# Turning normalised tiles in pairs in a decoder layer's two inner LayerNorms

### Which function is being tuned?

```python
x = layer_norm(ALPHA * x + 0.5 * swiglu_ffn(x, ffn1...), ln1_g, ln1_b)      # LayerNorm 1
u = x @ w_in + b_in
q, k, v, conv_in = split(u)
mixed = concat([attention(q, k, v, sinks), conv_module(conv_in)]) @ w_out + b_out
x = layer_norm(ALPHA * x + mixed, ln2_g, ln2_b)                             # LayerNorm 2
x = layer_norm(ALPHA * x + 0.5 * swiglu_ffn(x, ffn2...), ln3_g, ln3_b)
```

### Which lines change?

LayerNorm 1 turns the tiles (0, 1), (2, 3), (4, 5) as pairs and 6, 7 and 8 singly; LayerNorm 2 turns (0, 1), (2, 3), (4, 5) as pairs and 6 and 7 singly. A pair's turn is 32 transposes into banks 4 to 7, issued behind the matmuls of tile 2, 4 or 6; tile 6's turn is issued behind the matmuls of the last tile. An end of a pair has 256 columns; ScalarE has seven of them and VectorE nine, in two parts that stand after the statistics of two successive tiles. A turn waits for all ends of the turn before it and for the last normalised tile of its own. The single turns keep banks 6 and 7 and eight ends on each engine.

```diff
-LAG = 2
+TURNS = {"1": [(0, 1), (2, 3), (4, 5), (6,), (7,), (8,)], "2": [(0, 1), (2, 3), (4, 5), (6,), (7,)]}
+NACT = {1: 8, 2: 7}
+def turn_of(ln, n):
+    return [u for u, tiles in enumerate(TURNS[ln]) if n in tiles][0]
+def turn_after(ln, n):
+    last = 8 if ln == "1" else 7
+    return 3 if n == last else n // 2 - 1 if n % 2 == 0 and n >= 2 else None
+def ended(ln, u):
+    na = sum(NACT[len(tiles)] for tiles in TURNS[ln][:u + 1])
+    return na, KC * (u + 1) - na
+def ends(ln, u, part):
+    na = NACT[len(TURNS[ln][u])]
+    if len(TURNS[ln][u]) == 1:
+        return range(0, na), range(na, KC)
+    return (range(0, 4), range(na, 12)) if part == 0 else (range(4, na), range(12, KC))
...
+def pe_turn(e, m, ln, u):
+    tiles = TURNS[ln][u]
+    if u == 0:
+        if ln == "1":
+            e.wait_ge(m.sem("idb"), 16)
+    else:
+        na, nd = ended(ln, u - 1)
+        e.wait_ge(m.sem("act_xb" + ln), na)
+        e.wait_ge(m.sem("dve_xb" + ln), nd)
+    e.wait_ge(m.sem("act_tn" + ln), tiles[-1] + 1)
+    for k in range(KC):
+        for n in tiles:
+            mm = e.transpose(m.turned(tiles, k, n), m.tn[:, n % 2, k * 128:(k + 1) * 128], m.idb[:, 0:128])
+        if k in (7, KC - 1):
+            mm.then_inc(m.sem("pe_tr" + ln), 1)
...
 # act_tn
-        e.wait_ge(m.sem("pe_tr" + ln), 2 * (n - 1))
+        e.wait_ge(m.sem("pe_tr" + ln), 2 * turn_of(ln, n - 2) + 2)
...
 # act_xb, and dve_xb in the same way with ends(...)[1]
+    tiles = TURNS[ln][u]
+    t0 = (tiles[0] if ln == "1" else tiles[0] + 1) * 128
-    for k in range(8):
-        e.activation(m.xb[:, k, i * 128:(i + 1) * 128], m.psb[0][:, k * 128:(k + 1) * 128], AF.Identity,
+    for k in ends(ln, u, part)[0]:
+        e.activation(m.xb[:, k, t0:t0 + 128 * len(tiles)], m.turned(tiles, k), AF.Identity,
...
+def ln_ends(ln, n):
+    out = [(n // 2 - 1, n % 2)] if 2 <= n < 8 and n // 2 - 1 < 3 else []
+    if turn_after(ln, n) == 3:
+        out.append((3, 0))
+    return out
...
 # act_program, LayerNorm 1; LayerNorm 2 and VectorE's loops in the same way
     for n in range(9):
         act_std(e, m, "1", n, 3 * n + 1)
-        if n >= LAG:
-            act_xb(e, m, "1", n - LAG)
+        for u, part in ln_ends("1", n):
+            act_xb(e, m, "1", u, part)
         act_tn(e, m, "1", n)
...
 # pe_ffn; the output projection in the same way with "2" and i - 1
-                if f == 1 and dq == 3 and tile >= LAG:
-                    pe_turn(e, m, "1", tile - LAG)
+                if f == 1 and dq == 3 and turn_after("1", tile) is not None:
+                    pe_turn(e, m, "1", turn_after("1", tile))
...
+        def turned(tiles, k, n=None):
+            if len(tiles) == 2:
+                bank, at, size = 4 + k // 4, k % 4 * 256, 256
+            else:
+                bank, at, size = 6 + k // 8, k % 8 * 128, 128
```

More of the change, by code:

```diff
@@ L181, in pe_tiles_normal @@
 def pe_tiles_normal(e, m, ln, n):
[L183 to L194, removed]
-        for k in range(8):
-            mm = e.transpose(m.psb[b][:, k * 128:(k + 1) * 128],
-                             m.tn[:, n % 2, (8 * b + k) * 128:(8 * b + k + 1) * 128], m.idb[:, 0:128])
-        mm.then_inc(m.sem("pe_tr" + ln), 1)
+    na, nd = ended(ln, turn_of(ln, n - 1))
+    e.wait_ge(m.sem("act_xb" + ln), na)
[7 more added lines that the diff above has]
+        na, nd = ended(ln, u - 1)
+        e.wait_ge(m.sem("act_xb" + ln), na)
+        e.wait_ge(m.sem("dve_xb" + ln), nd)
+    e.wait_ge(m.sem("act_tn" + ln), tiles[-1] + 1)
[4 more added lines that the diff above has]
+            mm.then_inc(m.sem("pe_tr" + ln), 1)
 def pe_pair(e, m, f, i):
@@ L322, in pe_program @@
     pe_ffn(e, m, 1)
-    pe_turn(e, m, "1", 7)
+    pe_turn(e, m, "1", 4)
     it = -3
@@ L339, in pe_program @@
         if j == 1:
-            pe_turn(e, m, "1", 8)
+            pe_turn(e, m, "1", 5)
         if j == 17:
@@ L450, in pe_program @@
         half(j, 0, KC).then_inc(m.sem("pe_out"), 1)
-        if dq == 3 and i - 1 >= LAG:
-            pe_turn(e, m, "2", i - 1 - LAG)
-    pe_turn(e, m, "2", 6)
+        if dq == 3 and turn_after("2", i - 1) is not None:
+            pe_turn(e, m, "2", turn_after("2", i - 1))
     e.wait_ge(m.sem("dve_o"), 30)
     pe_pair(e, m, 2, 0)
-    pe_turn(e, m, "2", 7)
+    pe_turn(e, m, "2", 4)
     e.wait_ge(m.sem("dve_o"), 32)
@@ L475, in act_tn, with act_xb @@
     if n >= 2:
-        e.wait_ge(m.sem("pe_tr" + ln), 2 * (n - 1))
+        e.wait_ge(m.sem("pe_tr" + ln), 2 * turn_of(ln, n - 2) + 2)
     e.activation(m.tn[:, n % 2, :], m.r[:, i, :], AF.Identity, bias=m.st[:, i, 3:4],
                  scale=m.st[:, i, 2:3]).then_inc(m.sem("act_tn" + ln), 1)
-def act_xb(e, m, ln, n):
-    i = n if ln == "1" else n + 1
+def act_xb(e, m, ln, u, part=0):
+    tiles = TURNS[ln][u]
+    t0 = (tiles[0] if ln == "1" else tiles[0] + 1) * 128
     gc, bc = (C_LN1G, C_LN1B) if ln == "1" else (C_LN2G, C_LN2B)
-    e.wait_ge(m.sem("pe_tr" + ln), 2 * n + 1)
-    for k in range(8):
-        e.activation(m.xb[:, k, i * 128:(i + 1) * 128], m.psb[0][:, k * 128:(k + 1) * 128], AF.Identity,
+    e.wait_ge(m.sem("pe_tr" + ln), 2 * u + 1)
+    for k in ends(ln, u, part)[0]:
+        e.activation(m.xb[:, k, t0:t0 + 128 * len(tiles)], m.turned(tiles, k), AF.Identity,
                      bias=m.cst[:, bc + k:bc + k + 1],
                      scale=m.cst[:, gc + k:gc + k + 1]).then_inc(m.sem("act_xb" + ln), 1)
+def ln_ends(ln, n):
[3 more added lines that the diff above has]
+    return out
 def act_silu(e, m, f, i):
@@ L572, in act_program @@
         act_std(e, m, "1", n, 3 * n + 1)
-        if n >= LAG:
-            act_xb(e, m, "1", n - LAG)
+        for u, part in ln_ends("1", n):
+            act_xb(e, m, "1", u, part)
         act_tn(e, m, "1", n)
-    act_xb(e, m, "1", 7)
+    act_xb(e, m, "1", 4)
     it = -3
@@ L580, in act_program @@
         if j == 1:
-            act_xb(e, m, "1", 8)
+            act_xb(e, m, "1", 5)
         if j >= 18 and j % 2 == 1:
@@ L614, in act_program @@
         act_std(e, m, "2", n + 1, 3 * n + 1)
-        if n >= LAG:
-            act_xb(e, m, "2", n - LAG)
+        for u, part in ln_ends("2", n):
+            act_xb(e, m, "2", u, part)
         act_tn(e, m, "2", n)
-    act_xb(e, m, "2", 6)
     for i in range(len(PAIRS[2])):
@@ L621, in act_program @@
         if i == 0:
-            act_xb(e, m, "2", 7)
+            act_xb(e, m, "2", 4)
     base = n_down(2, NFB - 1)
@@ L658, in dve_stats, with dve_xb @@
     e.scalar_tensor_tensor(s[:, 3:4], s[:, 0:1], -1.0, s[:, 2:3], ALU.mult, ALU.mult).then_inc(st, 1)
-def dve_xb(e, m, ln, n):
-    i = n if ln == "1" else n + 1
+def dve_xb(e, m, ln, u, part=0):
+    tiles = TURNS[ln][u]
+    t0 = (tiles[0] if ln == "1" else tiles[0] + 1) * 128
     gc, bc = (C_LN1G, C_LN1B) if ln == "1" else (C_LN2G, C_LN2B)
-    e.wait_ge(m.sem("pe_tr" + ln), 2 * n + 2)
-    for k in range(8, KC):
-        e.tensor_scalar(m.xb[:, k, i * 128:(i + 1) * 128], m.psb[1][:, (k - 8) * 128:(k - 7) * 128],
+    e.wait_ge(m.sem("pe_tr" + ln), 2 * u + 2)
+    for k in ends(ln, u, part)[1]:
+        e.tensor_scalar(m.xb[:, k, t0:t0 + 128 * len(tiles)], m.turned(tiles, k),
                         m.cst[:, gc + k:gc + k + 1], m.cst[:, bc + k:bc + k + 1], ALU.mult,
@@ L715, in dve_ffn @@
             if f == 2 and i == 0:
-                dve_xb(e, m, "2", 7)
+                dve_xb(e, m, "2", 4)
             if f == 2 and 2 <= i < 10:
@@ L741, in dve_last1 @@
             dve_stats(e, m, "1", i, i, pos + 1)
[L742 to L745, removed]
+            for u, part in ln_ends("1", i):
+                dve_xb(e, m, "1", u, part)
+    dve_xb(e, m, "1", 4)
+    dve_xb(e, m, "1", 5)
 def dve_last2(e, m):
@@ L930, in dve_program @@
             dve_stats(e, m, "2", i, i - 1, j + 1)
-            if i - 1 >= LAG:
-                dve_xb(e, m, "2", i - 1 - LAG)
-    dve_xb(e, m, "2", 6)
+            for u, part in ln_ends("2", i - 1):
+                dve_xb(e, m, "2", u, part)
     dve_ffn(e, m, 2)
@@ L1150, in build_program @@
         m.psb = [m.ps[6][:, :].bitcast(BF16), m.ps[7][:, :].bitcast(BF16)]
+        def turned(tiles, k, n=None):
[3 more added lines that the diff above has]
+                bank, at, size = 6 + k // 8, k % 8 * 128, 128
+            if n is not None:
+                at, size = at + 128 * tiles.index(n), 128
+            return m.ps[bank][:, :].bitcast(BF16)[:, at:at + size]
+        m.turned = turned
         sp_program(nc.sync, m)
```

### What did one profiled run look like?

How to read it: one execution, slowest core, us unless ns; L and a number is a source line. 1 busy time by engine, 2 the same in 40 slices (tenths; PEclk the granted TensorE clock), 3 DMA queues, 4 the chain that set the end, 5 groups by cost and what they waited for, 6 DMA issues and landing times.

```text
span 2463.9 us, 33445 instructions; the slowest of 8 cores (2457.7 to 2463.9 us)
## 1 busy us (share of the span) xinstructions
PE 2361.7 (96%) x13297; PEld 1218.4 (49%) x13297; DVE 736.2 (30%) x1287; ACT 425.0 (17%) x964; POOL 142.7 (6%) x267
## 2 busy tenths in 40 slices
PE   6999999999999999989996698999999999999997
PEld 3664566546654665456663244444444444444443
DVE  0112211221112111677664456522211211121128
ACT  0000000000000000355664316100000000000024
POOL 2100000000000000000000000000000000000000
PEclk9999999999999999999998899999999999999999
DMA  9973443334433445115333344573444344434522
GB/s 146 206 157 58 85 69 65 66 70 70 69 52 71 76 69 85 31 52 87 63 56 89 74 96 65 85 118 67 88 70 84 65 82 81 74 71 84 84 75 120
DMA packets 52952, 201.59 MB, mean 82 GB/s; under 512 B 6848, under 2 KB 13120, under 8 KB 45760
## 3 DMA queue, kind: packets, MB, share of 16 engines
q0 software_dynamic: 42480, 165.21, 40.4%
q1 hardware_dynamic: 10320, 34.25, 4.3%
HBM read 347.62 MB, written 8.39 MB: 144 GB/s over the span
## 4 chain that ended last, share of the span: by engine, by line
PE 89%; ACT 4%; DVE 3%; issue 2%; SPq 2%; DMA 1%; POOL 0%; DVEq 0%; ACTq 0%; POOLq 0%
PE ps L177 58%; PE ps L230 25%; PE ps L404 3%; SPq L1031 2%; DMA xb<-xin 1%; ACT area L519 1%; PE ps L387 1%; ACT xb L487 1%; ACT area L477 0%; DVE xb L921 0%; ACT area L527 0%; DVE xb L667 0%; DVE r L697 0%; DVE xb L918 0%; PE ps L291 0%
## 5 line engine op out<-in xcount | busy, mean ns | idle before, releaser
L177 PE MATMUL ps<-xb,wring 128*128 128x384 bf16 (+3 forms) x8240 | 1488.1, 343 | 1.2 <-DMA wring<-wst 1.2
L177 PEld LDWEIGHTS ps<-xb,wring 128*128 128x128 bf16 x8240 | 805.7, 98 | 668.3 <-issue 10.5
L230 PE MATMUL ps<-area 128*128 128x512 bf16 x2904 | 630.2, 379 | 0.0
L705 DVE TENSOR_TENSOR area<-area,ps 128x384 bf16<-128x384 f32 (+1 forms) x220 | 133.7, 608 | 1152.0 <-PE ps L177 1152.0
L230 PEld LDWEIGHTS ps<-area 128*128 128x128 bf16 x2904 | 284.0, 98 | 340.7
L498 ACT ACTIVATE area<-ps 128x384 f32<-128x384 f32 (+1 forms) x220 | 117.4, 534 | 1654.1 <-PE ps L177 1638.1
L697 DVE SCALAR_TENSOR_TENSOR r<-ps,r 128x512 f32<-128x512 f32 x272 | 187.0, 690 | 370.8 <-PE ps L230 362.8
L948 POOL DMA_DIRECT2D wring<-wst x218 | 116.1, 534 | 1665.7 <-PE ps L177 1341.6
L404 PE MATMUL ps<-wring,area 128*128 128x512 bf16 x512 | 117.8, 388 | 11.8 <-ACT area L609 10.7
L404 PEld LDWEIGHTS ps<-wring,area 128*128 128x128 bf16 x512 | 50.3, 99 | 77.4 <-issue 22.2
L519 ACT ACTIVATE area<-area 128x256 bf16<-128x256 f32 x128 | 63.1, 497 | 5.0 <-DVE area L802 5.0
(11 more groups left out here) (96 smaller groups left out, 610.5 us busy)
## 6 DMA issues: line engine op xcount, KB each, us to landing
wring<-wst POOLq DMA_DIRECT2D x218, 512.0 KB, 5.8
area<-wdn POOLq DMA_DIRECT2D x31, 1408.0 KB, 11.5
r<-xrow SPq DMA_DIRECT2D x9, 1024.0 KB, 37.1
y<-r SPq DMA_DIRECT2D x7, 1024.0 KB, 3.9
wring<-area SPq DMA_DIRECT2D x80, 65.8 KB, 2.0
area<-vec SPq DMA_DIRECT2D x5, 1024.0 KB, 8.1
xb<-xin POOLq DMA_DIRECT2D x12, 384.0 KB, 24.3
r<-area SPq DMA_DIRECT2D x48, 65.8 KB, 2.0
```

What stands on the lines that cost most here:

```text
L177: mm = e.matmul(out, m.wring[:, w % NW, k, :], src(k), start=(k == 0), stop=(k == KC - 1))
L230: mm = e.matmul(m.ps[bank][:, :], m.hT[:, c, i * 128:(i + 1) * 128], m.dslot[slot][:, c, :], start=(c == 0), stop=(c == FB - 1))
L705: e.tensor_tensor(m.hT[:, c, t0:t0 + n], m.sil[:, i % 2, 0:n], m.ps[2 * (i % 2) + 1][:, 0:n], ALU.mult).then_inc(m.sem("dve_h%d" % f), 1)
```

### How fast was the old version?

| what | value |
|---|---|
| time, median of 3 runs | 2465.39 us (2464.48 to 2466.41) |
| profiled execution: its time, and the span of its slowest core | 2464.95 us, 2463.9 us |
| TensorE matmuls (PE) busy | 2361.7 us, 96% of the span |
| VectorE (DVE), ScalarE (ACT) busy | 736.2 us (30%), 425.0 us (17%) |
| turns (L196), from 1029.4 to 1544.3 us | 272 transposes, median 219 ns each |
| ends on ScalarE (L487) | 136, mean 507 ns, 49.8 us |
| ends on VectorE (L667) | 136, mean 337 ns, 35.9 us |
| turns waiting for ScalarE's ends | 13.8 us in 12 waits |

### What happened to the run time?

The kernel needs nearly the same time, 0.42% more.

The changed kernel takes 2475.72 us (median of 5, 2473.52 to 2476.77) against 2465.39 us (median of 5, 2463.33 to 2466.86): 10.3 us more, a ratio of 1.0042 with a 95% interval of 1.0031 to 1.0054.

A forecast was written before the change was run, and what follows sets the result against it. TensorE was taken to set the end nearly everywhere, its waits in both LayerNorms counting one for one. LayerNorm 2's 5.2 us plus LayerNorm 1's 2.3 gave 7.5 us more; predicted 2473 us, 8 in 10 between 2467 and 2480.

The forecast's parts named there:

- the waits outweigh the removed instructions: Both LayerNorms: new TensorE waits before pairs cost more than halving the paired ends' instructions saves; slower 0.75, faster 0.08.
- the odd tile's chain: VectorE's residual addition to ScalarE's first end 2.15 us, three wide ends 1.4, normalising activation 2.1: about 5.8 with handovers.
- LayerNorm 2 as 5.2 us: LayerNorm 2: two-tile period about 11.4 us against 9.9; carried to tile 6's single turn, about 5.2 us later.
- the clock term: A fall of TensorE's granted clock after the new waits, named as standing above the sum, with no size given.
- this carry to the turn of tile 6: LayerNorm 2: the longer pair periods carried to tile 6's single turn, which comes about 5.2 us later.
- LayerNorm 1 as 2.3 us: LayerNorm 1: waits of about 1.1 us a pair, period 12.7 us against 12.3; 2.3 us added there.
- The wait before tile 7: LayerNorm 1: the final wait of 5.07 us stays, since tile 6's ends still stand behind the last tile's statistics.
- The sum of 7.5 us: Whole kernel: 5.2 us for LayerNorm 2 plus 2.3 us for LayerNorm 1, 7.5 us more.

### Why was the prediction right, and where its sizes were off?

**The main cause.** The change made the program 10.3 us slower mainly because it put a pair's turn, its 32 transposes, behind only one tile of matmuls after the pair's odd tile, while the odd tile's way from VectorE's addition of its last sums to its finished normalised copy and the turn takes 5.73 us. In LayerNorm 2 the next tile's matmuls cover 3.35 us of that, so TensorE waited 2.49, 2.39 and 2.38 us before the three pairs (before the first, ScalarE's table load for the first root, 1.28 us, and the copy of the even tile stand in the chain in place of the ends), and those waits stand on the path that sets the end. When the same pairs were turned one tile later in LayerNorm 2, with four buffers for copies in place of two, the waits were gone and its stretch, from the table load for its first root to the turn of its last tile, went from 52.6 to 42.2 us (mean of the cores; 45.0 before the change). The whole took 2463.2 and 2465.4 us in its two executions, inside the spread of the kernel before.

**That the waits outweigh the removed instructions: right.** The ends, which bring a turned tile from its banks to `xb`, became 15 us cheaper in ScalarE's busy time (2.6 us a pair in LayerNorm 2, forecast about 2.5; on VectorE 1.2, forecast under 1). But they had held TensorE up by only 0.3 to 1.1 us a tile before, apart from one longer wait at the end of each LayerNorm, which stayed. The new waits were forecast as 2.5, 2.4 and 2.4 us in LayerNorm 2, as measured, and as 1.1 us in LayerNorm 1, where they measured 1.17, 1.09 and 1.09.

**That the odd tile's chain sets them: right.** It was taken as 2.15 us to ScalarE's first end, 1.4 for three ends of 256 columns and 2.1 for the copy, plus handovers, about 5.8, and measured 5.73; the three ends took 1.46. With ScalarE's ends moved out of the chain the waits before the second and third pair shrank by 0.57 us in both LayerNorms; the first, which has no ends ahead of it, stayed at 2.49 us in LayerNorm 2.

**LayerNorm 2 as 5.2 us: too small, by the clock term.** The prediction gave this carry to the turn of tile 6 without its addends. By that turn the slowest core of the changed kernel was 7.9 us later than that of before, counted from the table load for the first root. At the full clock throughout it would have been about 4.6 (an estimate: periods of 11.24, 11.24 and 9.84 us as rows at the full clock have them, the last on another core, instead of 12.89, 11.24 and 11.50). Rows bear it out: the estimate puts this turn 39.68 us behind the table load, and with ScalarE's ends moved out of the chain, which takes twice 0.57 us off, it came after 38.54 us on the three cores on which every pair's turn lasted 1.95 us. The other 3.3 us go with the granted clock, which was lower behind two of the three waits: a turn took 2.76 or 2.97 us in place of 1.95, and the first matmuls behind it were slower too. The prediction named this fall only as what stands above its sum. Some of it came back at the end, where the first matmuls after tile 6's turn took 7.66 us against 9.19. Over the cores the stretch grew by 7.6 us. With the pairs in LayerNorm 1 alone the kernel was about 3 us slower than before (0.2 to 5.7), so most of the loss lies in LayerNorm 2.

**LayerNorm 1 as 2.3 us: too large.** It was 1.4 us. A pair's period was 12.53 us, where 12.7 was forecast against 12.3 before, and from the first turn to that of tile 7 both kernels took 42.6 us. The loss there is the first pair's later start, 8.63 us behind the table load against 7.30 (means of the cores). No run turned LayerNorm 1's pairs a tile later, so its part rests on these rows. The wait before tile 7 stayed, as forecast: 5.24 us against 5.07.

**How near the total came.** The sum of 7.5 us meets 9.1 us in the two stretches: LayerNorm 1, taken 0.9 us too high, hid part of the 2.4 us that LayerNorm 2 was taken too low. So 2473 us against 2475.72 is in part luck; the waits and their cause are not.

**What is left open.** About 1.2 us of the 10.3 lie in stretches that the change does not touch, and no run here tells their cause from the spread of the cores. Why the granted clock was lower behind some of the waits and not behind others of the same length is open too.

### What carries over to other kernels?

Batching hand-overs saves instructions, but a batch is ready only with its last member: count the distance from there to its use, not from the first. Compare that member's chain, latencies and queue places included, with the independent work issued between, and if it is longer, move the use back and give the copies more buffers before judging the batch. In this kernel one tile of distance turned pairs from 7.6 us slower in LayerNorm 2 into 2.8 us faster, though the whole kernel then lay inside the spread of the one before.

### What did the runs show of the hardware that was not expected?

Behind a wait of about 2.4 us TensorE's granted clock was lower in some cases and not in others. Of two pair periods on one core of the changed kernel, each opened by a wait of 2.4 to 2.5 us, one had a mean granted clock of 0.87 and lasted 12.89 us, the next 1.00 and 11.24. Over its eight cores, 16 of the 24 turns behind such waits lasted 2.66 to 3.55 us and 8 lasted 1.95. The Trainium skill says in "TensorE: Matmul & The Clock Gate", section "What's actually happening", that a gate halves the array's clock when it has been idle; the trace agrees, with a granted clock of 0.50, the lower of its two levels (1.2 of 2.4 GHz), behind the wait of 4.45 us, in this window of the changed kernel:

```profile
1546.05:1547.90 1.85, 1.81 (x17) 1.84 (x18) 0.00 (x0) 0.70 (x3) 0.00 (x0) 0.50 1.00 177
```

Behind waits of 1.8 us, in the kernel with ScalarE's ends moved out of the chain, all 16 turns on the eight cores had their full-clock length of 1.95 us, and so had all 24 behind the waits of 1.1 to 1.2 us in LayerNorm 1 of the changed kernel.

VectorE's wide ends were cheaper than linear: in the changed kernel's groups by shape 256 columns took 404 ns and 128 columns 334. The Trainium skill's "VectorE: DVE Perf Modes", in the section on the errata, gives a cost that rises with the columns divided by an acceleration of 2 or 4; at 2 that would be 67 ns for 128 columns more (an estimate from that page), and the trace has 70.
